# ScalarE's PSUM-to-SBUF copies behind a norm signal TensorE one by one instead of once behind a drain

**Trace summary.** One profiled execution on the slowest core, in us unless ns is written; L12 is line 12 of the kernel. 1 busy time (PEld: TensorE's weight loads), 2 busy tenths in 40 slices (PEclk: granted clock), 3 DMA queues, 4 the chain that ended last, 5 costly groups with the idle time before them and its releaser, 6 DMA issues.

```text
span 1286.8 us, 21730 instructions
## 1 busy us (share of the span) xinstructions
PE 1143.1 (89%) x7581; PEld 619.8 (48%) x7581; DVE 592.2 (46%) x1664; ACT 229.8 (18%) x490; POOL 31.1 (2%) x172
## 2 busy tenths in 40 slices
PE   6899999986676978999988998998999989979995
PEld 5566645442222437844444445653444445535443
DVE  3555447431111223999766626544344424434442
ACT  2013322110000322010235313110000000000000
POOL 1001100000000000000110001000000000000000
PEclk9899898997777988999999997999999989989998
DMA  9997757999999880364331546599999999999994
GB/s 328 380 344 257 279 206 255 374 414 413 413 413 390 343 294 27 131 217 175 131 130 67 183 186 229 241 374 422 421 419 420 420 421 421 419 420 421 420 420 196
DMA packets 105746, 400.02 MB, mean 311 GB/s; under 512 B 12694, under 2 KB 21400, under 8 KB 76976
## 3 DMA queue, kind: packets, MB, share of 16 engines
q1 hardware_dynamic: 104704, 398.16, 78.9%
q10 hardware_dynamic: 816, 0.52, 0.2%
q0 software_dynamic: 128, 0.03, 0.0%
HBM read 397.60 MB, written 1.07 MB: 310 GB/s over the span
## 4 chain that ended last, share of the span: by engine, by line
PE 48%; DMA 7%; SPq 2%; DVE 2%; ACT 2%; issue 1%; ACTq 1%; DVEq 0%
PE ps L2503 17%; PE ps L530 11%; DMA ring<-in_w_exp_gu 7%; PE ps L563 6%; PE ps L486 5%; PE ps L499 3%; PE ps L2539 3%; SPq L986 1%; PE ps L476 1%; PE ps L2641 1%; SPq L228 1%; PE ps L549 0%; ACTq L1093 0%; DVE big L2303 0%; DVE big L2301 0%
## 5 line engine op out<-in xcount | busy, mean ns | idle before, releaser
L530 PE MATMUL ps<-ring,big 128*32 128x512 f32 x1552 | 266.3, 647 | 44.3 <-DMA ring<-in_w_up 25.3
L530 PE MATMUL ps<-big 128*32 128x512 f32 x576 | 138.2, 675 | 29.6 <-DMA big<-in_w_up 16.6
L530 PEld LDWEIGHTS ps<-ring,big 128*32 128x32 f32 x1552 | 72.4, 118 | 164.8 <-issue 164.8
L2503 PE MATMUL ps<-ring,big 128*128 128x512 f32 x320 | 139.5, 598 | 1.4 <-ACTq L1085 0.9
L486 PEld LDWEIGHTS ps<-big 128*128 128x128 bf16 x1776 | 104.4, 98 | 30.3 <-issue 28.0
L486 PE MATMUL ps<-big 128*128 128x128 bf16 x1776 | 113.5, 219 | 1.4 <-ACT big L337 1.4
L2289 DVE SCALAR_TENSOR_TENSOR big<-big 128x256 f32<-128x256 f32 x240 | 105.7, 481 | 9.3 <-issue 0.4
L563 PE MATMUL ps<-ring,big 128*32 128x512 f32 x624 | 101.8, 595 | 0.0
L2503 PEld LDWEIGHTS ps<-ring,big 128*128 128x128 f32 x320 | 61.3, 192 | 77.8 <-issue 76.0
L563 PE MATMUL ps<-big 128*32 128x512 f32 x448 | 79.9, 595 | 0.0
L499 PE MATMUL ps<-parts,slot_tok 128*128 128x512 f32 x280 | 75.0, 410 | 3.6 <-issue 3.6
(11 more groups left out here) (496 smaller groups left out, 1338.8 us busy)
## 6 DMA issues: line engine op xcount, KB each, us to landing
ring<-in_w_exp_gu SPq DMA_DIRECT2D x86, 1024.0 KB, 24.4
ring<-in_w_exp_down SPq DMA_DIRECT2D x37, 1024.0 KB, 24.7
big<-in_w_exp_gu SPq DMA_DIRECT2D x36, 1024.0 KB, 25.1
ring<-in_w_in SPq DMA_DIRECT2D x15, 2048.0 KB, 8.7
ring<-in_w_ada SPq DMA_DIRECT2D x12, 2048.0 KB, 16.6
big<-in_w_exp_down SPq DMA_DIRECT2D x24, 1024.0 KB, 24.7
ring<-in_w_gate SPq DMA_DIRECT2D x41, 512.0 KB, 14.1
ring<-in_w_up SPq DMA_DIRECT2D x41, 512.0 KB, 15.7
```

The lines of the kernel that those rows point to most:

```text
L530: last = pe.matmul(ps[rows, BG, :], m.xsT[:, k, rows], m.gu(gu[half][j], k % HALF), start=(k == 0), stop=(k == KC - 1), skip_group_check=True)
L2503: last = pe.matmul(bank, lhs(k), rhs(k), start=(k == 0 and start), stop=(k == kk - 1))
```

**Timings so far.**

| | before |
|---|---|
| time, median of three runs | 1289.1 us |
| the profiled execution | 1288.68 us, span 1286.8 us |
| TensorE matmul busy | 1143.1 us (89%) |
| VectorE busy | 592.2 us (46%) |
| ScalarE busy | 229.8 us (18%) |
| TensorE's mean granted clock | 0.938 of full speed |
| HBM read | 397.60 MB, 310 GB/s over the span |

**Task.**

```python
# first block
h = rms_norm(x, norm1_g);      z = h @ w_in          # mixer projections and gates
y = concat(stick_breaking_attention, mlstm, spatial_gating), each normed with a gain
x = x + y @ w_out
h2 = rms_norm(x, norm2_g)                            # router, then 32 experts, top 2 of a group
x = x + hierarchical_moe(h2)
x = x + sigmoid(rms_norm(x, ple_norm_g) @ ple_gate_w) * (p @ ple_proj_w)
x = rms_norm(x, final_g)
# second block
h = rms_norm(x, norm1_g) * (1 + sc1) + sh1
ca, cb, q, k, v, gate_conv, gate_attn = split(h @ w_in)   # 7168 columns
y_conv = conformer_conv(ca, cb);  y_attn = diff_attention(rope(norm(q)), rope(norm(k)), v)
x = x + g1 * ((sigmoid(gate_conv) * y_conv + sigmoid(gate_attn) * y_attn) @ w_out)
h2 = rms_norm(x, norm2_g) * (1 + sc2) + sh2
x = x + g2 * moe_ffn(h2)                             # router of 64 experts, top 8, and a shared expert
```

**Modification.** ScalarE's copies each carry the signal themselves, and the drain that stood behind the eight is gone. TensorE waits ahead of the chunk that a matmul needs, in the first product that uses the copies; later products of the same stage wait for nothing new. The first scores of the attention wait for the banks of k that lie where they write, and the transposes of k wait per bank for the copies of q. The per-layer gate's product still waits for all eight copies, without the drain.

```diff
@@ -1081,16 +1081,16 @@
             for c in range(KC):
                 act.wait_ge(ev(name), c // 2 + 1)
                 kw = {} if gain is None else dict(scale=cols[:, gain + c:gain + c + 1])
-                act.activation(hT[:, c, :], ps[:, bank0 + c // 2, (c % 2) * T:(c % 2 + 1) * T], ACT.Copy, **kw)
-            act.drain().then_inc(ev(done), 1)
+                act.activation(hT[:, c, :], ps[:, bank0 + c // 2, (c % 2) * T:(c % 2 + 1) * T], ACT.Copy, **kw).then_inc(
+                    ev(done), 1)
 
         def modulated_out(act, name, done, gain, shift):
 
             for c in range(KC):
                 act.wait_ge(ev(name), c // 2 + 1)
                 act.activation(hT[:, c, :], ps[:, 4 + c // 2, (c % 2) * T:(c % 2 + 1) * T], ACT.Identity,
-                               scale=mcols[:, gain + c:gain + c + 1], bias=mcols[:, shift + c:shift + c + 1])
-            act.drain().then_inc(ev(done), 1)
+                               scale=mcols[:, gain + c:gain + c + 1], bias=mcols[:, shift + c:shift + c + 1]).then_inc(
+                                   ev(done), 1)
 
         def scale_rows(dve, name, done, gain=None, out=hn_tm):
 
@@ -1129,12 +1129,14 @@
 
             pe.wait_ge(ev(f"w_in{loads[i]['slot']}"), loads[i]["here"])
 
-        def transposes(pe, src, bank0, name, ready=None):
+        def transposes(pe, src, bank0, name, ready=None, free=None):
 
             for t in range(TT):
                 if ready:
                     pe.wait_ge(ev(ready), t + 1)
                 for c in range(KC):
+                    if free and t == 0 and c % 2 == 0:
+                        pe.wait_ge(ev(free), c + 2)
                     last = pe.transpose(ps[:, bank0 + c // 2, (c % 2) * T + t * P:(c % 2) * T + (t + 1) * P],
                                         src[:, t, c * P:(c + 1) * P], ident[:])
                     if t == TT - 1 and c % 2:
@@ -1300,8 +1302,7 @@
                 for c in range(KC):
                     act.wait_ge(ev("h_T"), c // 2 + 1)
                     act.activation(hT[:, c, :], ps[:, c // 2, (c % 2) * T:(c % 2 + 1) * T], ACT.Copy,
-                                   scale=cols[:, R_N1 + c:R_N1 + c + 1])
-                act.drain().then_inc(ev("hT_ready"), 1)
+                                   scale=cols[:, R_N1 + c:R_N1 + c + 1]).then_inc(ev("hT_ready"), 1)
 
                 g = 0
                 def take(dst, view, func=ACT.Copy, **kw):
@@ -1421,8 +1422,8 @@
 
                     act.wait_ge(ev("y_T"), i + 1)
                     for c in Y_SETS[i]:
-                        act.activation(hT[:, c, :], y_place(c), ACT.Copy, scale=cols[:, R_YG + c:R_YG + c + 1])
-                    act.drain().then_inc(ev("yT_ready"), 1)
+                        act.activation(hT[:, c, :], y_place(c), ACT.Copy, scale=cols[:, R_YG + c:R_YG + c + 1]).then_inc(
+                            ev("yT_ready"), 1)
                 mixer_out(0)
                 mixer_out(1)
                 rstd(24, 8, "yb_ss", "yb_rstd", MLD)
@@ -1437,8 +1438,8 @@
                     for b in range(4):
                         act.wait_ge(ev("h2_T"), 4 * t + b + 1)
                         act.copy(hT[:, 2 * b:2 * b + 2, t * P:(t + 1) * P],
-                                 ps[:, 4 + b, :].rearrange("p (c t) -> p c t", c=2)[:, :, t * P:(t + 1) * P])
-                    act.drain().then_inc(ev("h2T_ready"), 1)
+                                 ps[:, 4 + b, :].rearrange("p (c t) -> p c t", c=2)[:, :, t * P:(t + 1) * P]).then_inc(
+                                     ev("h2T_ready"), 1)
                     last_part(act, m1, ev, (t,))
                 act.wait_ge(ev("g_shift"), 1)
                 for t in range(TT):
@@ -1763,7 +1764,6 @@
                 pe.transpose(ps[:, 7, 64:94], tap_rows[:], ident[0:30, 0:30]).then_inc(ev("rows_T"), 1)
 
                 transposes(pe, hn_tm, 0, "h_T", "hn1")
-                pe.wait_ge(ev("hT_ready"), 1)
                 pe.wait_ge(ev("consts"), 1)
 
                 g = 0
@@ -1779,6 +1779,7 @@
                         g += 1
                 pe.wait_ge(ev("gatew_in"), 48)
                 for k in range(KC):
+                    pe.wait_ge(ev("hT_ready"), max(2, k + 1))
                     for j in range(2):
                         last = pe.matmul(ps[32 * j:32 * j + MLH, 0, 0:T], gate_w[:, k, j * MLH:(j + 1) * MLH], hT[:, k, :],
                                          start=(k == 0), stop=(k == KC - 1), skip_group_check=True)
@@ -1941,12 +1942,12 @@
 
                     w = loads[L_OUT[n]]["dst"]
                     for k in chunks:
+                        pe.wait_ge(ev("yT_ready"), sum(Y_SETS, ()).index(k) + 1)
                         last = pe.matmul(ps[:, 2 * n + t, :], hT[:, k, t * P:(t + 1) * P], w[:, k, :], start=(k == 0),
                                          stop=(k == Y_SETS[2][-1]))
                     return last
 
                 mixer_T(0, "ya_ready")
-                pe.wait_ge(ev("yT_ready"), 1)
                 arrived(pe, L_OUT[0])
                 mixed_product(0, 0, Y_SETS[0])
                 mixed_product(1, 0, Y_SETS[0])
@@ -1955,7 +1956,6 @@
                 mixed_product(0, 1, Y_SETS[0])
                 mixer_T(2, "y_ready")
                 mixed_product(1, 1, Y_SETS[0])
-                pe.wait_ge(ev("yT_ready"), 3)
                 def rows_T(t):
 
                     pe.wait_ge(ev("h2_ready"), t + 1)
@@ -1967,8 +1967,9 @@
 
                 def route(t):
 
-                    pe.wait_ge(ev("h2T_ready"), t + 1)
                     for k in range(KC):
+                        if k % 2 == 0:
+                            pe.wait_ge(ev("h2T_ready"), 4 * t + k // 2 + 1)
                         last = pe.matmul(ps[:, 2 * t, 0:36], hT[:, k, t * P:(t + 1) * P], rw[:, k, :], start=(k == 0),
                                          stop=(k == KC - 1))
                     last.then_inc(ev("router"), 1)
@@ -2022,7 +2023,7 @@
                 pe.wait_ge(ev("h3_ready"), TT)
                 transposes(pe, hn_tm, 0, "h3_T", "hn3_ready")
                 ple_project(1)
-                pe.wait_ge(ev("h3T_ready"), 1)
+                pe.wait_ge(ev("h3T_ready"), KC)
                 for t in range(TT):
                     for n in range(2):
                         arrived(pe, L_PLE[n])
@@ -2159,8 +2160,7 @@
                 for j, dst in enumerate((qT, kT)):
                     for c in range(KC):
                         act.wait_ge(ev("qk_T"), 4 * j + c // 2 + 1)
-                        act.copy(dst[:, c, :], ps[:, 4 + c // 2, (c % 2) * T:(c % 2 + 1) * T])
-                    act.drain().then_inc(ev("qkT_ready"), 1)
+                        act.copy(dst[:, c, :], ps[:, 4 + c // 2, (c % 2) * T:(c % 2 + 1) * T]).then_inc(ev("qkT_ready"), 1)
                     if j == 0:
                         gate_out(2)
 
@@ -2498,8 +2498,10 @@
 
             @second.tensor
             def _(pe):
-                def product(bank, lhs, rhs, name=None, kk=KC, start=True):
+                def product(bank, lhs, rhs, name=None, kk=KC, start=True, ready=None, at_least=1):
                     for k in range(kk):
+                        if ready:
+                            pe.wait_ge(ev(ready), max(at_least, k + 1))
                         last = pe.matmul(bank, lhs(k), rhs(k), start=(k == 0 and start), stop=(k == kk - 1))
                     if name:
                         last.then_inc(ev(name), 1)
@@ -2512,7 +2514,6 @@
                     pe.transpose(ps[:, 0, 124 * j:124 * j + 124], drows[:, j, :], ident[0:124, 0:124])
                 pe.transpose(ps[:, 0, 256:256 + 9 * KC], crows, ident[0:9 * KC, 0:9 * KC]).then_inc(ev("dw_T"), 1)
                 transposes(pe, hn_tm, 4, "h5_T", "hn5_ready")
-                pe.wait_ge(ev("h5T_ready"), 1)
                 for c in range(KC):
                     a, b = loads[L_A[2 * (c // 4)]], loads[L_A[2 * (c // 4) + 1]]
                     if c % 4 == 0:
@@ -2522,7 +2523,7 @@
                         pe.wait_ge(ev("u_out"), c - 1)
                     for j, w in enumerate((a["dst"], b["dst"])):
                         product(ps[:, 2 * (c % 2) + j, 0:T], lambda k: w[:, k, (c % 4) * P:(c % 4 + 1) * P],
-                                lambda k: hT[:, k, :], "u_proj")
+                                lambda k: hT[:, k, :], "u_proj", ready="h5T_ready" if c + j == 0 else None)
                 for g in range(12):
                     if g % 2 == 0:
                         arrived(pe, L_QKV[g // 2])
@@ -2549,11 +2550,11 @@
                 transposes(pe, q_tm, 4, "qk_T")
                 gate(2)
                 pe.wait_ge(ev("k2_ready"), 1)
-                pe.wait_ge(ev("qkT_ready"), 1)
-                transposes(pe, k_tm, 4, "qk_T")
-                pe.wait_ge(ev("qkT_ready"), 2)
+                transposes(pe, k_tm, 4, "qk_T", free="qkT_ready")
 
                 def scores(h):
+                    if h < 2:
+                        pe.wait_ge(ev("qkT_ready"), KC + KC // 2 * (h + 1))
```

(8 more changed lines are left out.)

**Estimate beforehand.** The prediction took the kernel, where the change acts, as bound by a TensorE-ScalarE-TensorE chain of transposes, eight copies and products. 6.4 us in the second block, in all about 7 us, gave 1282.0 us, range 1278.5 to 1286.0.

**Outcome.** New time over old: 0.9913, so faster.

The kernel after takes 1280.45 us in the median of five runs (1276.62 to 1286.85), the kernel before 1289.49 (1287.65 to 1294.41). The ratio is 0.9913, with a 95% interval of 0.9884 to 0.9942. Of 1289.1 us that is 11.2 us less, 7.5 to 15.0 by the interval.

A forecast was written before the change was run, and what follows sets the result against it.

The forecast's parts named there:

- A gain is at most the wait that TensorE now shows there: Where the change acts, the copies keep their pace, so TensorE's shown wait caps the gain; long products gain nearly all of it.
- The sum for the second block: Input products 2.7 us, first scores about 1.1, output product 0.9 and second router about 1.7: 6.4 us.
- Ahead of the input products: Second block: the first product runs beside the eight copies and ends just behind the last; 2.7 us of wait should go.
- Ahead of the output product: Second block: the output product behind y2 loses its wait of 0.9 us.
- Ahead of the second router: The router's first eight matmuls, 0.23 us each, fit under the copies: about 1.7 us of a 2.64 us wait.
- a chunk of the input product: Second block's input products: nine matmuls take 3.81 us, 0.42 each, against 0.47 per copy, so the product fits beside the copies.
- The first scores: Second block's attention: scores can start with four of eight copies of k done, half of 2.31 us, about 1.1 us.
- The copies keep their pace: Where the change acts, it leaves the copies' own pace as it was, 0.47 us per copy ahead of the input products.
- The first block: First gates' 2 us given back waiting for weights; mixer's output up to 1.3, router perhaps half, first expert stage about 1 us.
- the mixer's and the router's microsecond: First block: the mixer's output gains up to 1.3 us, the router perhaps half a microsecond.
- The second expert stage moves with its start: The second expert stage starts when its router is done, and its DMA stream moves with it.
- The feared way to the other side: Added waits delay TensorE's weight loads, or shifted load order lengthens a long DMA wait in the second expert stage: about 1291 us.

**Why the prediction was right in its direction and too small in its size.**

**The main cause.** The kernel became 11.2 us faster (7.5 to 15.0), because in the second block TensorE now runs its products under ScalarE's copies and no longer waits for the last of eight, and because it then spends less of these products at 1.2 GHz. With the second block's change alone the kernel was at a ratio of 0.9911 (0.9876 to 0.9946), the same as with all of it (0.9913). In the traces the second block up to its first expert products took 339.1 and 339.3 us without the change and 329.7 and 328.3 with it: 10.2 us.

**"A gain is at most the wait that TensorE now shows there": this step failed.** That step says that a stage gives back no more than the pause which the trace shows in it; what the pause does to the clock of the matmuls behind it was put at nothing. The forecast was 1282.0 us with a range of 1278.5 to 1286.0; 0.9913 of 1289.1 is 1277.9, just below it. The sum for the second block was 6.4 us, and 10.2 were measured. The missing part is mostly the clock:
- Ahead of the input products 2.7 us were forecast. With the pause the stretch from the block's first transposes to the end of these products took 148.7 to 148.9 us in four traces, without it 144.2 to 145.5 in three: 3.9 us in the mean. With the pause filled by useless matmuls, so that the products started as late as before, they still took 137.94 us instead of 139.62, at a granted clock of 1.00 from the first on. By the granted clock of each microsecond, the low clock cost these products 1.6 to 1.7 us in the four traces with the pause, and 0, 0.6 and 1.2 us in the three without; take that off, and they take 137.7 to 137.9 us in all eight. So of the 3.9 us some 2.7 are the earlier start and some 1.0 to 1.2 the clock. It was not this pause that first brought the clock down: it was at 0.50 already in the transposes ahead of it, in all eight traces, behind a pause of 9.5 us. With this one pause put back into the kernel after, 5.9 us of gain were left.
- Ahead of the output product 0.9 us were forecast. The stage, with the last transposes ahead of it, became 2.7 us shorter (31.3 to 28.6). Before, the granted clock read 0.66 in a stretch of 5 us around this pause, and now it reads 1.00. With every copy signalling but TensorE still waiting for all eight, the pause was there and the clock stayed at 1.00, and the stage took 29.7 us: so some 1.1 us are the pause and some 1.6 the clock. With this pause alone put back into the kernel after the stage took 31.36 us again.
- Ahead of the second router 1.7 us were forecast. The stage took 34.7 to 35.6 us in the four traces with the change there and 37.0 to 37.5 in three without: 2.1 us in the mean. This term was a little small.

**The matmuls were read at half their number.** The forecast priced a chunk of the input product at one matmul of 0.42 us, against 0.47 us for a copy, and let the first product end just behind the last copy. But one float32 matmul of the program shows as two in the trace: the three useless matmuls put ahead of the input products are six there, and the two ahead of the output product four. A chunk thus takes 0.85 us at that pace. And 0.42 us is the pace at 1.2 GHz, as the same shape ran at 0.22 us each elsewhere in the kernel before:

```profile
18.45 20.99 PE L1776 MATMUL ps<-big,ring 128*128 128x256 f32 x96
```

So the row that the forecast went by held the low clock that its sum left out. The first product of after ended some 1.5 us behind the last copy. That the earlier start came out as forecast all the same is luck: a product slower than the copies never waits for them. The second router's eight matmuls are sixteen in the trace too, 3.7 us and not half of it.

**The first scores: right.** Half of the copies of k, 1.1 us, was the forecast; the stretch from the input products to y2's transposes went from 122.0 to 120.9 us.

**The copies keep their pace: right.** Eight take 3.76 us in both kernels, also while products read what they wrote. TensorE's added waits cost nothing that shows: with every pause gone the output product runs at 27.48 us, the same as where it has no waits for chunks inside.

**The drain: of no worth by itself, as the forecast implied by putting no price on it.** With every copy signalling and no drain, but TensorE still waiting for all eight, the ratio was 0.9993 (0.9969 to 1.0017). The drain's record in the trace is 2.5 to 2.6 us long, but nearly all of it is the copies' own time: the products started 9.19 us behind the first transposes without it, 9.21 with it.

**The first block: about 1 us was forecast, and zero can't be ruled out.** With the first block's change alone the ratio was 0.9988 (0.9966 to 1.001). One part can be read: the first gates begin 2.1 us earlier (12.76 us for 14.90), and by the third weight matrix it is gone, as TensorE waits 5.9 us for it until 45.3 us in both kernels. What became of the mixer's and the router's microsecond stays open: the second block began anywhere from 481.9 to 489.5 us in eight traces, and at 487.1 in one whose first block was that of before.

**The second expert stage moves with its start: right.** It took 463.8 to 466.0 us in all eight traces, with 26 to 28 us of TensorE's waits for weights in each, so what was saved ahead of it arrived at the end. The feared way to the other side, a growing wait for weights there, did not happen.

**What to carry to other kernels.**

Price a pause of TensorE in front of a long row of matmuls by two terms: its length, and what the matmuls behind it lose at the lower clock. Read the second from the granted clock of short stretches on both sides of the pause, and from the mean duration of the same matmuls; here it was 1.6 to 1.7 us behind the pause of 2.7 us, and 1.6 us in three of four traces behind the pause of 0.9. To part the two, fill the pause with matmuls into a free bank: what the products gain then is the clock alone. Compare a matmul with the same shape elsewhere in the trace before its duration goes into a sum, and count how many rows one matmul of the program makes. A drain behind a row of copies is not a cost by its record; what costs is that the consumer waits for the last copy.

**What the runs showed of the hardware that was not expected.**

- Putting back a pause as short as 0.86 us brought the clock down, where TensorE had paused 1.47 us already and had done only transposes since its last products, 1.04 us of them ahead of the 1.47 us and 1.09 us behind. Without the 0.86 us it did not fall: the output product then took 27.48 us every time. With it, the product took 29.3 to 29.4 us three times and 27.75 once, so the fall depends on more than the pauses' lengths; on what, and what part the transposes have in it, no run here shows.
- The same kernel has executions up to 13 us apart without any difference in its work: before went from 1284.79 to 1297.91 us over all runs. In the first block the low clock is a large part of it. Over the first 480 us the mean granted clock was 0.899 to 0.903 in the four traces whose second block began at 481.9 to 483.7 us, and 0.890 to 0.893 in the four where it began at 487.1 to 489.5; the difference of the two means, 0.0094 of 480 us, is an estimated 4.5 us of the 5.7 us between the starts. Kernels with and without the change in the first block are in both groups. TensorE's timeline at the mixer's output product, of before and of the profiled run of after, has the same 12 matmuls at

```profile
165.42 5.42 PE L1944 MATMUL ps<-ring,big 128*128 128x512 f32 x12 [1.32 <-ACTq L1425]
```

```profile
167.69 8.01 PE L1946 MATMUL ps<-ring,big 128*128 128x512 f32 x12 [0.66 <-ACT big L1425]
```

although the second of them has the shorter pause ahead of it. A difference of 1 us in a kernel of this kind has to be read from the stages of a trace, not from its time.
